# Two of four token tiles of a product-key expert layer, gathered or computed densely

## The chip, the cores and the metric

The kernel runs on one core of a Trainium2 chip. The metric is the device time of one execution in microseconds (us). The profile is one execution taken by the hardware profiler. Its engines: PE is TensorE (matmuls; PEld its weight loads), DVE is VectorE, ACT is ScalarE, POOL is GpSimd, SP is SyncE, which only issues DMAs here. 16 DMA engines serve all queues.

## What is computed

Two transformer blocks over 512 tokens of width 1024, in float32. The first (attention, gated feed-forward) and the front of the second (two recurrences, gates, projections) are not touched. The end of the second is the expert layer, and after it a residual and a norm:

```python
# N_KEYS = 128, N_EXPERTS = 16384, P_HEADS = 8, P_TOPK = 16
q = (xf @ w_pq).reshape(n_tok, P_HEADS, 2, P_DHALF)
s = jnp.einsum('thpd,phkd->thpk', q, sub_keys)
top_s, top_i = lax.top_k(s, P_TOPK)
cand_s = top_s[:, :, 0, :, None] + top_s[:, :, 1, None, :]      # 16 x 16 for each head
cand_i = top_i[:, :, 0, :, None] * N_KEYS + top_i[:, :, 1, None, :]
best_s, pos = lax.top_k(cand_s.reshape(...), P_TOPK)
idx = jnp.take_along_axis(cand_i.reshape(...), pos, axis=-1)     # 8 x 16 experts for each token
gate = jax.nn.softmax(best_s, axis=-1)
...
u = expert_u[it]                                                 # (128 tokens, 128 experts, 1024)
h = gelu(einsum('td,tkd->tk', xt, u))
v = expert_v[it]
y = einsum('tk,tkd->td', gt * h, v)
```

Each token uses 128 of the 16384 experts. An expert is one row of `expert_u` and one of `expert_v`; the kernel holds both side by side in one table `experts` of 16384 rows of 8 KB.

## The kernel before

The 512 tokens are four tiles of 128 (`TT` = 4). A tile has one token in each of the 128 partitions and 128 expert columns (`PAIRS` = 128). All that follows is one long program for each engine; an engine runs its own list in order, and semaphores link the lists.

**Ahead of the experts** (to about 1655 us) SP streams 211 weight chunks of 512 KB through a ring of four (`RING`). ACT makes the upper part of a chunk, POOL or DVE subtracts it from the chunk for the lower part (`lower`, line 2535; `query_weight_low`, line 2493), and PE multiplies three times (`three`, line 526): upper by upper, upper by lower, lower by upper.

**The expert stage** goes over columns in pairs, 64 pairs for each tile, 256 in all.
- POOL gathers a column (`gather`, line 2568): one indirect DMA, whose 128 row numbers are a column of `idxu`, brings 128 rows of 8 KB, one for each token of the tile. There are 8 row buffers for the first 88 columns and 10 later. It waits until PE has used the buffer (`v_used`).
- DVE multiplies the first half of each row by the token's vector and sums it (line 2515, the dot).
- ACT takes the gelu for two columns (line 1870), multiplies by the gate (line 1876) and puts the result on a diagonal (line 1880).
- PE adds diagonal times second half of the rows into two banks of PSUM (lines 1220 and 1242), 512 columns each; each such float32 matmul is two instructions in the trace.
- Beside this DVE finds the experts of later columns in 17 pieces of two heads (`best`, line 2402, in 12 steps spread over pairs by `TOP_AT`), PE makes the scores (`key_scores`), and in tile 0 PE also does the last query projections (`query_half`).
- For each tile at its end: residual on PE, `finish` on ACT, `scale_out` on DVE, a store by SP.

The order of the work is written out by hand: the tables `CHUNK_AT`, `SCORES_AT`, `TOP_AT`, `LOWER_AT` say behind which pair a step stands, the same on every engine.

Of the kernel before, what the change touches and what calls it, by code (L numbers as in the profile page):

```python
# [24 lines left out]
F32 = mybir.dt.float32  # L25
# [16 lines left out]
H = 8  # L42
# [19 lines left out]
UV = 10  # L62
ROWS = 8
# [32 lines left out]
for _name, _w in [("ident", P), ("flip", P), ("ones", P), ("causal", P), ("decay_causal", P), ("level", P * len(LEVELS)),  # L96
                  ("sel", H * P), ("reset", SEQ), ("iota16", TOPK)]:
    CONST[_name] = (_at, _at + _w)
    _at += _w
# [16 lines left out]
def build(nc, xT, weights, params, beta_alpha_w, consts, toeplitz, sinks, keys, final_norm, experts, out):  # L116

    with ExitStack() as ctx:
# [9 lines left out]
        scratch = nc.dram_tensor("toeplitz_rows", [H, TOE], F32, kind="Internal")  # L128

# [27 lines left out]
        at_query_w = ROWS * 2 * D + 2 * PH * NKEYS + PH * SEQ  # L157
        query_w_r, = second_names(("query_w_r", at_arena + at_query_w, QUERY_W * DT, P))
        query_w_r = query_w_r[:, :, :].rearrange("p (c k) m -> p c k m", k=DT)
        ring = sb("ring", [P, RING, DT, P])  # L160
# [3 lines left out]
        con = sb("con", [P, CONST_W])  # L164
        par = sb("par", [P, PARAM_W])
# [74 lines left out]
        def blocks(n):  # L240
# [21 lines left out]
        keys_in = sem("keys_in")  # L262
        h_moved = sem("h_moved")
        toe_out = sem("toe_out")
        bias_in = sem("bias_in")
# [17 lines left out]
        pe_link = sem("pe_link")  # L283
# [26 lines left out]
        conv_in = sem("conv_in")  # L310
# [10 lines left out]
            "dots", "gelu", "coef", "gates_set", "diag", "v_used", "y_ready", "y_act", "y_out", "stored")}  # L321
        uv_in = [sem(f"uv_in{i}") for i in range(UV)]
        uv_first = [sem(f"uv_first{i}") for i in range(8)]
# [52 lines left out]
        at = ROWS * 2 * D  # L376
# [3 lines left out]
        diag = region(at, UV, P); at += UV * P  # L380
        top_v = region(at, 4, TOPK); at += 4 * TOPK
# [13 lines left out]
        h2tok = [gtmp[:, :, :].rearrange("p a b -> p (a b)")[:, 0:D]]  # L395
        h2tok += [ring[:, i, :, :].rearrange("p a b -> p (a b)") for i in range(1, TT)]

        level_at = CONST["level"][0]
        first_rows = [uv[:, 0, :], uv[:, 1, :], uv[:, 2, :], uv[:, 3, :], con[:, level_at:level_at + 2 * D], spare]
        first_rows += [flat_h[:, 0:2 * D], flat_h[:, 2 * D:4 * D]]  # L400
        rows_of = [uv[:, i, :] for i in (4, 5, 6, 7, 0, 1, 2, 3)] + first_rows[4:6]
        UV0 = len(first_rows)
        assert CONST["iota16"][0] >= level_at + 2 * D

# [6 lines left out]
        SCORES_AT = {7: 2, 21: 3, 38: 4, 46: 5, 56: 6}  # L411
        TOKENS_AT = {39: 1, 40: 2, 41: 3}
        SWITCH = 88
        STEPS = 12
        TOP_AT = {}
        for _p, _first, _pairs in ((1, 0, 5), (2, 7, 6), (3, 22, 7), (4, 39, 7), (5, 47, 9), (6, 57, 7)):
# [3 lines left out]
        for n in range(PARTS, NPARTS - 2):  # L420
            for _after, _steps in ((2, (0, 1, 2)), (5, (3, 4, 5)), (8, (6, 7, 8)), (11, (9,)), (14, (10, 11))):
                TOP_AT[n * PART // 2 + _after, 1] = [(n + 3, _i) for _i in _steps]
        GATE_AT = {pair: _p for (pair, _), _steps in TOP_AT.items() for _p, _i in _steps if _i == 8}

        def piece(p):

            n = max(0, p - 1)
            heads = slice(p, p + 1) if p < 2 else slice(0, 2)
            bank = (6, 5)[p] if p < 2 else 6 + n % 2  # L430
            return n // PARTS, n % PARTS, heads, range(2 * heads.start, 2 * heads.stop), bank

        LAST_PAIR = TT * PAIRS // 2 - 1

        def buffer(e):

            n = e - SWITCH
            return (e % UV0, first_rows[e % UV0]) if e < SWITCH else (n % UV, rows_of[n % UV])
# [16 lines left out]
        outb, squares = (w_hi_f[:, i, :, :].rearrange("p a b -> p (a b)") for i in range(2))  # L455
# [8 lines left out]
        def _(sp):  # L464
            sp.wait_ge(x_in[0], 16)
# [2265 lines left out]
```

## Time and profile before

| | |
|---|---|
| median of 3 runs | 2978.86 us (2976.84 to 2979.61) |
| span of the profiled execution | 2980.4 us |
| PE, DVE, ACT, POOL busy | 2634.8, 1693.7, 1119.0, 1017.2 us |
| read from HBM, written | 671.71 MB, 8.45 MB |
| POOL gathers in the span | 512 |

A row of the trace names the line of the kernel, the engine, the operation, and the tile that it writes and those that it reads. A matmul's duration holds its way through the array, so the distance between starts tells the rate and not the duration. Busy time and idle time are per engine; behind an arrow stands what ended the idle time.

### The profile page before, as it was taken

How to read it: one execution, taken by the hardware profiler on the slowest of the kernel's cores; microseconds unless marked ns; L12 is line 12 of the kernel's file. 1: busy time of each engine (PE TensorE's matmuls, PEld its weight loads, DVE VectorE, ACT ScalarE, POOL GpSimd, SP SyncE). 2: the span in 40 equal slices, each digit the busy share in tenths (PEclk: the TensorE clock that was granted, in tenths of full speed). 3: DMA queues.
4: the chain of work that ended last, by engine and by line, in shares of the span. 5: the costliest groups of instructions: out<-in, count | busy, mean ns of one | idle time of the engine just before them, and what ended most of it. 6: DMA issues, size and time to landing. Idle time of an engine off the chain costs nothing.

```text
span 2980.4 us, 31627 instructions
## 1 busy us (share of the span) xinstructions
PE 2634.8 (88%) x11146; PEld 1761.3 (59%) x11146; DVE 1693.7 (57%) x3199; ACT 1119.0 (38%) x2564; POOL 1017.2 (34%) x702
## 2 busy tenths in 40 slices
PE   7998999998998999999999899877777777777776
PEld 6776688885778978889788655333333333333322
DVE  2176444414686432459426677786666666666644
ACT  3255422223676353345634333333222322232222
POOL 3210344442000014443144444444443444444432
PEclk9999999999999999999999999999999999999999
DMA  4111233333320013321234899999999999999997
GB/s 149 51 36 46 75 92 98 99 103 123 135 80 7 1 60 96 99 71 43 97 95 146 352 390 413 420 422 422 421 421 420 421 422 416 416 419 421 412 422 322
DMA packets 118970, 682.02 MB, mean 229 GB/s; under 512 B 16360, under 2 KB 17832, under 8 KB 52400
## 3 DMA queue, kind: packets, MB, share of 16 engines
q0 software_dynamic: 73728, 536.90, 43.5%
q1 hardware_dynamic: 32720, 116.93, 12.4%
q10 hardware_dynamic: 12384, 26.38, 2.5%
q8 instruction: 82, 1.34, 0.2%
q14 instruction: 56, 0.46, 0.0%
HBM read 671.71 MB, written 8.45 MB: 228 GB/s over the span
## 4 chain that ended last, share of the span: by engine, by line
PE 56%; DMA 25%; DVE 9%; ACT 4%; issue 4%; POOL 1%; ACTq 0%; DVEq 0%; PEldq 0%; PEld 0%; POOLq 0%
DMA arena<-in_experts,arena 25%; PE ps L528 12%; PE ps L529 12%; PE ps L530 12%; PE ps L1242 5%; PE ps L1220 5%; DVE arena L2515 3%; PE ps L911 1%; PE ps L950 1%; PE ps L682 1%; ACT coef L1876 1%; PE ps L712 1%; PE ps L1068 1%; PE ps L928 1%; POOL arena L2576 1%
## 5 line engine op out<-in xcount | busy, mean ns | idle before, releaser
L1242 PE MATMUL ps<-arena 128*128 128x512 f32 x1384 | 657.1, 620 | 180.2 <-ACT arena L1880 179.3
L2539 POOL TENSOR_TENSOR ring_r<-ring,w_hi 128x1024 fp32r<-128x1024 f32 x171 | 416.8, 2438 | 1124.7 <-ACT w_hi L1266 1008.0
L2576 POOL DMA_INDIRECT arena<-in_experts,arena x437 | 473.3, 1083 | 592.7 <-PE ps L1242 453.3
L2515 DVE SCALAR_TENSOR_TENSOR arena<-arena,ring 128x1024 f32<-128x1024 f32 x346 | 421.0, 1225 | 314.5 <-DMA arena<-in_experts,arena 312.4
L1242 PEld LDWEIGHTS ps<-arena 128*128 128x128 f32 x1384 | 261.0, 196 | 564.9 <-ACT arena L1880 285.7
L528 PE MATMUL ps<-hi_r,w_hi 128*128 128x512 f32 x1120 | 452.5, 404 | 18.6 <-DVE low_r L2040 6.8
L530 PE MATMUL ps<-hi_r,ring_r 128*128 128x512 f32 x1088 | 426.0, 391 | 0.0
L1870 ACT ACTIVATE hgel<-hdot 128x2 f32<-128x2 f32 (+1 forms) x257 | 52.4, 204 | 798.7 <-DVE arena L2515 770.9
L529 PE MATMUL ps<-slot_r,w_hi 128*128 128x512 f32 x896 | 349.7, 390 | 0.0
L1266 ACT ACTIVATE w_hi<-ring 128x1024 fp32r<-128x1024 f32 x171 | 180.9, 1059 | 433.5 <-PE ps L530 427.5
L528 PEld LDWEIGHTS ps<-hi_r,w_hi 128*128 128x128 f32 x1120 | 211.7, 189 | 77.4 <-issue 26.7
L530 PEld LDWEIGHTS ps<-hi_r,ring_r 128*128 128x128 f32 x1088 | 205.7, 189 | 43.9
L529 PEld LDWEIGHTS ps<-slot_r,w_hi 128*128 128x128 f32 x896 | 168.7, 188 | 39.4 <-issue 6.5
L1220 PE MATMUL ps<-arena 128*128 128x512 f32 x364 | 170.9, 612 | 21.9 <-ACT arena L1880 21.9
L1880 ACT ACTIVATE arena<-con,coef 128x128 f32<-128x128 f32 x512 | 174.2, 388 | 0.1
L2515 DVE SCALAR_TENSOR_TENSOR arena<-arena,gtmp 128x1024 f32<-128x1024 f32 x91 | 111.0, 1224 | 60.7 <-DMA arena<-in_experts,arena 59.7
L529 PE MATMUL ps<-low_r,w_hi 128*128 128x512 f32 x352 | 137.7, 391 | 0.0
L1220 PEld LDWEIGHTS ps<-arena 128*128 128x128 f32 x364 | 69.5, 195 | 110.1 <-issue 75.9
L1876 ACT ACTIVATE coef<-arena,hgel 128x1 f32<-128x1 f32 x512 | 123.2, 288 | 8.5
L1242 PE MATMUL ps<-con,arena 128*128 128x512 f32 x152 | 78.9, 643 | 42.4 <-ACT arena L1880 42.4
L1488 ACT ACTIVATE w_hi<-ring 128x1024 fp32r<-128x1024 f32 x40 | 42.5, 1064 | 164.0 <-PE ps L530 164.0
L2576 POOL DMA_INDIRECT con<-in_experts,arena x53 | 55.0, 1038 | 119.2 <-PE ps L1242 80.2
(386 smaller groups left out, 4265.0 us busy)
## 6 DMA issues: line engine op xcount, KB each, us to landing
ring<-in_weights SPq DMA_DIRECT2D x211, 512.0 KB, 3.6
arena<-in_experts,arena POOLq DMA_INDIRECT x437, 11.2
h_rest<-h_all ACTq DMA_DIRECT2D x2, 2048.0 KB, 8.1
arena<-decay_rows ACTq DMA_DIRECT2D x2, 2048.0 KB, 12.4
arena<-low_rest ACTq DMA_DIRECT2D x2, 2048.0 KB, 10.4
h_all<-in_xT ACTq DMA_DIRECT2D x2, 1056.0 KB, 6.5
h_all<-in_xT ACTq DMA_DIRECT2D x1, 2048.0 KB, 7.9
low_rest<-slot_r ACTq DMA_DIRECT2D x1, 2048.0 KB, 7.5
```

Of the source, the lines that this page charges most:

```text
L528: mm(out, x[0], y[0], start=start, stop=False)
L529: mm(out, x[0], y[1], start=False, stop=False)
L530: return mm(out, x[1], y[0], start=False, stop=stop)
L1220: last = mm(ps[:, half, :], diag[:, at, :], rows_[:, D + half * 512:D + half * 512 + 512], start=e == 0, stop=False)
L1242: last = mm(ps[:, yb + half, :], diag[:, at, :], rows_[:, D + half * 512:D + half * 512 + 512], start=e % PAIRS == 0, stop=e == TT * PAIRS ...
L1266: fn(w_hi[:, n % PAIR], raw, ACT.Copy).then_inc(hi_ready, 1)
L1870: fn(hgel[:, g:g + n], hdot[:, g:g + n], ACT.Gelu).then_inc(s["gelu"], 1)
L1876: fn(coef[:, g + j:g + j + 1], gates[:, t, col:col + 1], ACT.Copy, scale=hgel[:, g + j:g + j + 1]).then_inc(s["coef"], 1)
L1880: fn(diag[:, g + j, :], ident, ACT.Copy, scale=coef[:, g + j:g + j + 1]).then_inc(s["diag"], 1)
L2515: last = v.scalar_tensor_tensor(rows_[:, 0:D], rows_[:, 0:D], 1.0, h2tok[t], ALU.mult, ALU.mult, accum_out=hdot[:, at:at + 1])
L2539: g_.tensor_tensor(low, raw, w_hi[:, n % PAIR].bitcast(F32), ALU.subtract).then_inc(w_ready, 1)
L2576: g_.indirect_dma_start(rows, None, experts, bass.IndirectOffsetOnAxis(ap=idxu[:, t, col:col + 1], axis=0)).then_inc(landed, 16)
```

## The change

Tiles 0 and 1 stay gathered (`GATHERED` = 2). For tiles 2 and 3 (256 tokens, `WIDE`) every expert is computed for every token, with a matrix of gates that is zero where the expert isn't the token's.

- **Gate matrix.** `gate_rows` in HBM, 16384 x 256 float32, 16.8 MB. SP fills it with zeros by one DMA behind weight chunk 119. POOL then adds the gates of tiles 2 and 3 into it, one indirect DMA with an add for each column (`scatter`): 128 single elements; 256 columns in groups of eight (`SCATTER_AT`).
- **Dense steps.** 128 steps of 128 experts. `first_layers`, a copy of `expert_u` laid out for PE, and the second halves of `experts` are streamed as chunks of 512 KB through a ring of six. In step i PE computes the first layer of block i (`dense_first`: 24 matmuls of 256 columns) and the second layer of block i-6 (`dense_second`: 12 of 512 columns, into four banks). ACT makes upper parts and gelus, POOL the lower parts of first-layer chunks (`first_low`), DVE those of second-layer chunks (`second_low`) and of the products gelu times gate (`coef_product`, `coef_low`).
- **Schedule.** Steps 0 to 5 stand in pairs 50 to 63, steps 6 to 127 in pairs 64 to 127 (58 pairs with two steps, six with one), the last six after the last pair. The order of pieces is new: those of tiles 2 and 3 come before those of tile 1, four or five pairs each.
- **Tile 1** adds its rows on DVE (`add_row`) instead of PE, two columns behind the dot. Row buffers: 8 throughout.
- Outputs, residuals and squares move to freed places; some semaphores are merged.

```diff
-UV = 10
-ROWS = 8
+UV = 8
+ROWS = 4
+GATHERED = 2
+DENSE = NEXP // P
+WIDE = (TT - GATHERED) * P
+LAG = 6
+HELD = 8
...
+        DENSE_RING, DENSE_HI, KEPT_G, KEPT_C = 6, 4, 3, 3
...
+        def u_chunk(i):
+            return i if i < LAG else 2 * i - LAG
+        def v_chunk(j):
+            return 2 * j + LAG + 1 if j + LAG < DENSE else DENSE + j
...
+        STEPS_IN = DENSE + LAG
+        DENSE_AT = {50: [0], 53: [1], 56: [2], 62: [3], 63: [4, 5]}
+        for _i in range(LAG, STEPS_IN - LAG):
+            DENSE_AT.setdefault(GATHERED * PAIRS // 4 + (_i - LAG) * (PAIRS // 2) // (DENSE - LAG), []).append(_i)
+        DENSE_LAST = range(STEPS_IN - LAG, STEPS_IN)
...
+        PIECES = [(0, 0), (0, 0), (0, 1), (2, 0), (3, 0), (0, 2), (2, 1), (3, 1), (2, 2), (0, 3), (3, 2), (2, 3), (3, 3),
+                  (1, 0), (1, 1), (1, 2), (1, 3)]
+        PIECE_AT = [None, (0, 5), (7, 4), (11, 4), (15, 4), (21, 4), (25, 4), (29, 4), (33, 4), (38, 4), (42, 4), (46, 4), (50, 4),
+                    (54, 5), (68, 6), (84, 6), (100, 6)]
...
+        SCATTER_AT = {}
+        _next = 0
+        for _p in range(2, len(PIECES)):
+            if PIECES[_p][0] >= GATHERED:
+                _next = max(_next, sum(PIECE_AT[_p]) + 4)
+                for _q in range(4):
+                    SCATTER_AT[_next] = (_p, _q)
+                    _next += 1
...
+        def freed_rows(eng, e):
+            if e < PAIRS:
+                eng.wait_ge(s["v_used"], e + 1)
+            else:
+                eng.wait_ge(s["v_summed"], e - PAIRS + 1)
...
         def _(sp):
+                if first == 0:
+                    sp.wait_ge(keys_zeroed, 2)
+                    sp.dma_start(gate_rows.ap().rearrange("(p n t) o -> p n (t o)", p=P, t=WIDE),
+                                 zeros[:, :].unsqueeze(1).to_broadcast([P, NEXP // P, WIDE])).then_inc(s["rows_zero"], 16)
...
+            def load(m, source):
+                if m >= DENSE_RING:
+                    sp.wait_ge(s["dense_done"], m - DENSE_RING + 1)
+                elif m == RING:
+                    sp.wait_ge(s["x_ready"], 1)
+                sp.dma_start(dense_home(m)[0], source.rearrange("p (k m) -> p k m", m=P)).then_inc(dense_in[m % DENSE_RING], 16)
...
         def _(pe):
+            def dense_first(i):
+                pe.wait_ge(s["u_low"], i + 1)
...
+                if i >= 1:
+                    pe.wait_ge(s["h_taken"], i)
+                w = dense_upper_home(u_chunk(i)), dense_home(u_chunk(i))[1]
+                for k in range(DT):
+                    last = three(ps[:, H_BANK, 0:WIDE], [p[:, k, :] for p in w],
+                                 [dense_x[:, k, :], dense_x[:, DT + k, :]], k == 0, k == DT - 1)
+                last.then_inc(s["dense_done"], 1)
+            def dense_second(j):
+                pe.wait_ge(s["v_low"], j + 1)
+                pe.wait_ge(s["c_low"], j + 1)
...
+                last.then_inc(s["dense_done"], 1)
+            def dense_step(i):
+                if i < DENSE:
+                    dense_first(i)
+                if i >= LAG:
+                    dense_second(i - LAG)
...
         def _(act):
+            def dense_upper(m):
+                act.wait_ge(dense_in[m % DENSE_RING], 16 * (m // DENSE_RING + 1))
+                if m >= DENSE_HI:
+                    act.wait_ge(s["dense_done"], m - DENSE_HI + 1)
+                fn(dense_upper_home(m), dense_home(m)[0], ACT.Copy).then_inc(s["dense_hi"], 1)
+            def coef_upper(j):
+                act.wait_ge(s["c_set"], j + 1)
+                if j >= KEPT_C:
+                    act.wait_ge(s["dense_done"], v_chunk(j - KEPT_C) + 1)
+                fn(coef_r[:, j % KEPT_C, :], held[:, j % HELD, :], ACT.Copy).then_inc(s["c_upper"], 1)
+            def dense_step(i):
+                if 1 <= i <= DENSE:
+                    dense_gelu(i - 1)
+                if 0 <= i + 2 - LAG < DENSE:
+                    coef_upper(i + 2 - LAG)
+                if i + 1 < DENSE:
+                    dense_upper(u_chunk(i + 1))
+                if 0 <= i + 1 - LAG < DENSE:
+                    dense_upper(v_chunk(i + 1 - LAG))
...
         def _(dve):
+            def add_row(e):
+                dve.wait_ge(s["coef"], e + 1)
...
+                    dve.wait_ge(s["v_summed"], e - PAIRS)
+                    v.scalar_tensor_tensor(y_sum, row, coef[:, e % UV:e % UV + 1], y_sum, ALU.mult, ALU.add
+                                           ).then_inc(s["v_summed"], 1)
+            def dense_step(i):
+                if 0 <= i + 3 - LAG < DENSE:
+                    coef_product(i + 3 - LAG)
+                if 0 <= i + 2 - LAG < DENSE:
+                    coef_low(i + 2 - LAG)
+                if 0 <= i + 1 - LAG < DENSE:
+                    second_low(i + 1 - LAG)
...
+                for e in (2 * pair, 2 * pair + 1):
...
+                    last = v.scalar_tensor_tensor(row, row, 1.0, h2tok[t], ALU.mult, ALU.mult, accum_out=hdot[:, at:at + 1])
+                    if e % 2:
+                        last.then_inc(s["dots"], 1)
+                    if e - 2 >= PAIRS:
+                        add_row(e - 2)
...
+                for i in DENSE_AT.get(pair, ()):
+                    dense_step(i)
...
         def _(pool):
+            def gather(e):
+                pool.wait_ge(s["idx_ready"], piece_of(e) + 1)
+                if e >= UV:
+                    freed_rows(pool, e - UV)
...
+            def scatter(p, quarter):
...
+                for col in range(first, first + PART // 4):
+                    g_.indirect_dma_start(gate_rows.ap(), bass.IndirectOffsetOnAxis(ap=idxu[:, t, col:col + 1], axis=0),
+                                          gates[:, t, col:col + 1], None, compute_op=ALU.add).then_inc(sent, 16)
+            def first_low(i):
+                m = u_chunk(i)
+                pool.wait_ge(s["dense_hi"], m + 1)
+                raw, low = dense_home(m)
+                g_.tensor_tensor(low, raw, dense_upper_home(m).bitcast(F32), ALU.subtract).then_inc(s["u_low"], 1)
+            AHEAD = UV // 2
+            for pair in range(GATHERED * PAIRS // 2 + AHEAD):
+                if pair < GATHERED * PAIRS // 2:
+                    for e in (2 * pair, 2 * pair + 1):
...
+                        gather(e)
+                    if pair in SCATTER_AT:
+                        scatter(*SCATTER_AT[pair])
+                if pair - AHEAD == min(DENSE_AT) - 1:
+                    first_low(0)
+                for i in DENSE_AT.get(pair - AHEAD, ()):
+                    if i + 1 < DENSE:
+                        first_low(i + 1)
```

## Rows read from the trace of the kernel before

**Rows 1.** Page, part 2: bytes moved, 40 equal slices of the span.
```profile
GB/s 149 51 36 46 75 92 98 99 103 123 135 80 7 1 60 96 99 71 43 97 95 146 352 390 413 420 422 422 421 421 420 421 422 416 416 419 421 412 422 322
```
**Rows 2.** Windows: tile 0, then tiles 1 to 3; busy us (instructions).
```profile
core 0: us, PE busy (x) PEld busy (x) DVE busy (x) ACT busy (x) POOL busy (x), PEclk, DMA share, GB/s
1655.00:1985.00 330.00, 296.29 (x841) 155.44 (x840) 232.97 (x601) 113.07 (x346) 149.65 (x129) 0.96 0.99 408
1985.00:2952.00 967.00, 743.72 (x1675) 305.58 (x1673) 626.97 (x1483) 287.20 (x1008) 406.26 (x384) 0.97 1.01 419
```
**Rows 3.** Waits, 1655 to 2952 us: who for whom; total, times, longest.
```profile
DVE arena L2515 <- DMA arena<-in_experts,arena: 363.4, 300, 3.4
```
**Rows 4.** Page, part 3: the gathers' queue; and the gathers' time to landing.
```profile
q0 software_dynamic: 73728, 536.90, 43.5%
...
DMA to landing us min/median/max: 8.8/11.2/14.2
```
**Rows 5.** SP's issues, 893 to 1095 us (start, length, count); a large write's landing.
```profile
892.76 199.18 SPq L473 DMA_DIRECT2D ring<-in_weights  x2
...
h_rest<-h_all ACTq DMA_DIRECT2D x2, 2048.0 KB, 8.1
```
**Rows 6.** Timeline of DVE and POOL at the first gathers: start, us, what.
```profile
1654.67 1.23 DVE L2497 TENSOR_TENSOR query_w_r<-arena,w_hi 128x1024 fp32r<-128x1024 f32 x1
...
1654.84 2.04 POOL L2576 DMA_INDIRECT arena<-in_experts,arena  x1 [8.56 <-DVE arena L2471]
...
1660.19 0.94 POOL L2576 DMA_INDIRECT arena<-in_experts,arena  x1 [0.30 <-issue]
1661.44 0.94 POOL L2576 DMA_INDIRECT con<-in_experts,arena  x1 [0.30 <-issue]
...
1662.48 1.23 DVE L2515 SCALAR_TENSOR_TENSOR arena<-arena,gtmp 128x1024 f32<-128x1024 f32 x1 [3.40 <-DMA arena<-in_experts,arena]
```
**Rows 7.** Windows of line 2515, the dots, alone: DVE busy us (instructions).
```profile
1985.00:2952.00 967.00, 468.14 (x766) 0.97 1.01 419
```
**Rows 8.** Timeline of PE, 256-column matmuls: the first and last of 47.
```profile
1318.17 0.28 PE L529 MATMUL ps<-ring_r,hi_r 128*128 128x256 f32 x1
...
1323.68 0.28 PE L530 MATMUL ps<-w_hi,slot_r 128*128 128x256 f32 x1
```
**Rows 9.** Windows: 60 us of 512-column matmuls, columns as in rows 2.
```profile
1500.00:1560.00 60.00, 60.00 (x266) 49.69 (x265) 10.04 (x7) 18.27 (x26) 26.43 (x11) 1.00 0.31 96
```
**Rows 10.** Durations, min/median/max in ns by line; and one group's mean.
```profile
L1266 ACT ACTIVATE w_hi<-ring x171: 1037/1062/1066, 14.4 to 1831.5; 128x1024 fp32r<-128x1024 f32 x171
...
L1648 ACT ACTIVATE h_all<-ps 128x256 f32<-128x256 f32 x48 | 18.5, 385 | 24.2 <-PE ps L911 24.2
...
L2539 POOL TENSOR_TENSOR ring_r<-ring,w_hi x171: 2339/2391/3152, 15.5 to 1643.9; 128x1024 fp32r<-128x1024 f32 x171
...
L2497 DVE TENSOR_TENSOR ring_r<-ring,w_hi x8: 1219/1222/1222, 1698.6 to 1833.8; 128x1024 fp32r<-128x1024 f32 x8
```
**Rows 11.** Timeline of DVE: a 256-wide product four times, two dots.
```profile
2307.08 1.43 DVE L2461 TENSOR_TENSOR arena<-arena 128x256 f32<-128x256 f32 x4
2308.55 1.23 DVE L2515 SCALAR_TENSOR_TENSOR arena<-arena,ring 128x1024 f32<-128x1024 f32 x1
...
2309.70 1.22 DVE L2515 SCALAR_TENSOR_TENSOR arena<-arena,ring 128x1024 f32<-128x1024 f32 x1
```
**Rows 12.** Timeline of POOL and DVE where both start a two-input operation.
```profile
1407.72 2.36 POOL L2564 TENSOR_TENSOR h_all<-arena 128x1024 f32<-128x1024 f32 x1 [4.49 <-ACT arena L1769]
...
1407.76 3.40 DVE L2317 TENSOR_TENSOR ring_r<-ring,w_hi 128x1024 fp32r<-128x1024 f32 x1
1411.08 1.21 DVE L2330 TENSOR_TENSOR h_all<-arena 128x1024 f32<-128x1024 f32 x1
```
**Rows 13.** Timeline of PE behind two gaps; windows of PE (busy, clock, DMA).
```profile
2299.43 9.87 PE L1242 MATMUL ps<-arena 128*128 128x512 f32 x16 [4.17 <-ACT arena L1880]
...
2461.63 3.47 PE L1242 MATMUL ps<-con,arena 128*128 128x512 f32 x4 [4.17 <-ACT arena L1880]
2464.89 9.00 PE L1242 MATMUL ps<-arena 128*128 128x512 f32 x20
...
2461.60:2464.90 3.30, 3.27 (x5) 0.56 1.00 417
```
**Rows 14.** Timeline of ACT: the table load ahead of the last norm.
```profile
2972.44 1.28 ACT L1308 ACT_TABLE_LOAD   x1
```

More of the change, by code:

```diff
@@ L464, in _, with store @@
         def _(sp):
+            def store(t):
+                for half in range(2):
+                    sp.wait_ge(s["y_out"], 2 * t + half + 1)
+                    sp.dma_start(out[t * P:(t + 1) * P, half * 512:half * 512 + 512].rearrange("p (a b) -> p a b", b=P),
+                                 outs[t][:, 4 * half:4 * half + 4, :]).then_inc(s["stored"], 16)
             sp.wait_ge(x_in[0], 16)
@@ L496, in _ @@
+            for t in range(1, TT):
+                store(t)
+            sp.wait_ge(s["stored"], 32 * TT)
         @block.tensor
@@ L1204, in _ @@
             pe.wait_ge(s["tok_out"], 2)
[L1205 to L1208 removed]
+            for pair in range(GATHERED * PAIRS // 2):
                 if pair in HALF_AT:
@@ L1211, in _ @@
                 if pair in SCORES_AT:
[L1212 removed]
+                    pe.wait_ge(evac, TILE["pq"] + 4 * PIECES[SCORES_AT[pair]][1] + 4)
                     key_scores(SCORES_AT[pair])
[L1214 to L1222 removed]
@@ new lines, in _ @@
+                if pair == TOKENS_AT:
+                    by_tokens(1, 4)
+                if pair == ROOTS_AT:
+                    root_rows()
+                if pair < PAIRS // 2:
+                    for e in (2 * pair, 2 * pair + 1):
+                        pe.wait_ge(s["diag"], e + 1)
+                        for half in range(2):
+                            last = mm(ps[:, half, :], diag[:, e % UV, :], rows_of[e % UV][:, D + half * 512:D + half * 512 + 512],
+                                      start=e == 0, stop=False)
+                        last.then_inc(s["v_used"], 1)
@@ L2524, in _ @@
                     best(p, step)
-                if t >= 1 and of_tile == 9:
-                    scale_out(t - 1)
-            scale_out(TT - 1)
+                if pair == ROOTS_AT + 1:
+                    scale_x()
+                    lower_x()
+                for i in DENSE_AT.get(pair, ()):
+                    dense_step(i)
+            for i in DENSE_LAST:
+                if i == DENSE_LAST[0]:
+                    for e in range(GATHERED * PAIRS - 2, GATHERED * PAIRS):
+                        add_row(e)
+                dense_step(i)
+            for t in range(GATHERED, TT):
+                scale_out(t)
         @block.gpsimd
```

447 lines of the change are left out of this document (259 added, 188 removed).

## The prediction

> **What bounds the kernel now.** I read the time line of bytes first, then two windows, then the waits, then single instructions. In the bytes per slice [rows 1] the kernel has two halves: up to slice 22 (1639 us) at most 149 GB/s, and, two slices on, 412 to 422 until the last one. The windows [rows 2] say the same: from the first gather at 1655 us to the last at 2952 us the DMA engines are busy 0.99 and 1.01 of the time, and no compute engine is. In the waits [rows 3] DVE, which takes each gathered row block first, waits for the gather 363 us. Transfers bound this half: 512 gathers and 536.9 MB [rows 4] at 419 GB/s. Tile 0 (128 gathers, 64 pairs) took 330 us, 5.16 us a pair; tiles 1 to 3 took 967 us. The diff touches this half, so I cost tile 0 ("stage 0") and everything after it ("stage 1") anew and leave the 1655 us ahead as they are.
>
> **Bytes.** Two tiles stay gathered (268 MB), the tables are streamed once (134 MB), the gate matrix is read back (17 MB): 419 MB, 996 us at 421 GB/s. If bytes stayed the bound that would save 301 us. The zero fill of 17 MB is issued behind weight chunk 119; on SP's queue the three later loads stand behind it, and then none is issued for 199 us [rows 5]. A 2 MB write took 8.1 us [rows 5], eight of them 65 us, and twice that with rows a quarter as long still fits. I cost it at nothing; uncovered it would be 65 to 130 us.
>
> **Stage 0: GpSimd gets 256 scatters.** They stand in 32 of the 64 pairs (19 to 26, 33 to 44, 50 to 61), eight in each behind that pair's two gathers. No row shows a scatter. 
>
> The Trainium skill (SBUF — State Buffer, "Who interferes with whom") infers that such a DVE instruction takes only the read half of the port it shares with GpSimd and leaves descriptor generation alone. By that rule a start would cost 1.25 us and the total would be 50 us lower; the 2.04 us row speaks against it.
>
> In 23 other pairs (7 to 18, 27 to 32, 45 to 49) a top-k piece is packed into four pairs where before it had six to nine. A piece costs DVE about 15 us: in the second window DVE's 627 us less the dots' 468 leaves 159 us, for ten pieces and three output scalings [rows 2, 7]. A pair is then 2.3 for two dots, 3.8 for its quarter of a piece, 0.7 for weight subtractions and waits: 6.8 us, 156 us in all. The nine pairs left go at 5.16 us (46 us). Four early subtractions on GpSimd add 10 us. Stage 0: 448 + 156 + 46 + 10 = 660 us instead of 330; bounds 600 and 820.
>
> **Stage 1: prices.** It has 64 pairs of tile 1 and 122 dense steps, two to a pair but for six pairs. A step:
> - TensorE, `dense_first`: 24 matmuls of 256 columns, one every 0.12 us (5.51 us for 46 starts) [rows 8], 2.9 us; `dense_second`: 12 of 512 columns, one every 0.226 us (266 in 60 us) [rows 9], 2.7 us. Together 5.6.
> - ACT: two upper parts of 1.06 us and one 256-wide copy, 0.38 [rows 10], behind a gelu: 2.5 us from the point at which TensorE is done with the step before.
> - GpSimd: one subtraction of 2.39 us [rows 10].
> - DVE: two 256-wide products of 0.36 and a subtraction of 1.22 whose place in the line is 1.15 [rows 10, 11].
> Each pair adds four passes over 1024 columns on DVE (two dots, two `add_row`), one start every 1.15 us [rows 11], 4.6 us.
>
> The first limit is the port: a DVE instruction with two SBUF inputs and a GpSimd subtraction don't overlap. At 1407.7 us both start, GpSimd takes 2.36 us as alone, and DVE's 1.21 us become 3.40 [rows 12]. Per pair that is 4.6 + 2 x 1.87 + 2 x 2.39 = 13.1 us, more than TensorE's 11.2 or the bytes' 10.6 (4.46 MB).
>
> The second limit I take to bind: **a loop through four engines**. GpSimd's gather for pair P waits until DVE has done `add_row(2P-8)` and `(2P-7)`. An `add_row` runs two experts behind its dot, so that is in DVE's pair P-3. Behind these gathers, in the same queue, stand the subtractions of `DENSE_AT[P-4]`, one step further each. Call the steps of DVE's pair r `a` and `b`: step b of pair r-1 and step a of pair r can start on TensorE only after DVE's additions in pair r. DVE's own step b of pair r needs ACT's upper part of a second-layer chunk, and that buffer (four upper parts, three coefficient slots) is free only when TensorE has ended step a of pair r. Then comes pair r+1. Around once:
> - DVE, two dots and two additions: 4.6
> - GpSimd, last gather 0.94 + 0.30 + subtraction 2.39 + a hop: 3.8
> - TensorE, two steps: 11.2 + drain 0.3 = 11.5
> - TensorE's clock: 2.2. It has been idle 12 us by then. After a gap of 4.17 us, at a granted clock of 0.56 of its full 2.4 GHz, four matmuls took 3.47 us, 0.87 each, and the next twenty 0.45 [rows 13], 1.7 us lost; with 16 in 9.87 us behind another such gap, 2.8 us [rows 13]. I take the middle; ends are 0 and 11 (all at 1.2 GHz, the lower of its two levels).
> - ACT: 2.6; DVE's product and subtraction: 1.3
> Sum 26.0 us for two steps, 20.4 where a pair has one. The last gather is for pair 127, so the loop holds in pairs 65 to 124: 54 x 26.0 + 6 x 20.4 = 1526 us. The four pairs outside go at the port's 14 us (56). Four top-k pieces run in this stage; the half of each placed between the two dots lies on the loop, 30 us. Stage 1: 1612 us. The gathers of tile 1 (2.5 us each) and the streams are hidden in this.
>
> **The end.** Six steps with only a second layer, about 3.8 us each (TensorE 2.7, or ACT and DVE one after the other 3.0, and hops), 23 us; then two `finish` where before the stretch from the last table load to the end was 8 us [rows 14]: 12 us. 35 us, in place of the same 8 and the last tile's rest.
>
> **Sum.** 1655 + 660 + 8 (first landing: 1654.8 to 1662.5 [rows 6]) + 1612 + 35 = 3970 us, against a span of 2980.4. The median of the runs, 2978.9, lies 1.5 us under that span, so 3968; I say 3970.
>
> **Rivals.**
> 1. *The loop does not close*, because a wait that I put on it is met early: the port then sets stage 1, 64 x 14 us less the six single steps, 870 to 915 us, and the time is 1663 + 660 + 915 + 35 = 3273 us. For it: every other dependency has three steps of slack. Against: the order in GpSimd's queue is in the diff.
> 2. *Bytes stay the bound*, the other side: GpSimd's and DVE's new work lies beside the transfers as most of the old work did. Then it is 1663 + 996 + 35 = 2694 us. It needs a pair of tile 1 within 10.6 us and a scatter pair within about 5; from a scatter of 0.5 us a start and a subtraction that does not hold the port on, it decides. Against it are [rows 6, 12].
> 3. *The scatters are slow in the queue*, not in their issue: they add into memory element by element, on the queue of the gathers. No row shows such a transfer. The first gather was taken 5.6 us after its issue ended [rows 6], 2.5 us of it bytes (1.05 MB at 419 GB/s); if a scatter held the queue for the other 3.1 us, a scatter pair would be 8 x 3.1 + 2 x 2.5 = 30 us and the time 3970 + 500 = 4470. The Trainium skill (DMA: Bandwidth & Descriptors, "Specifications" and "Latency and other measured facts") has transfers under 512 B done as read-modify-write and a round trip to HBM of at least 0.8 us; eight in turn in each engine would be 6.4 us a scatter, an estimate from that page, and the time about 5300.
> 4. *The tables are not hidden by the change as described*: the dense tiles wait for their loads (six chunks of ring). A load is issued three steps ahead, which is 39 us in a loop of 26 us a pair and 21 us at the port's 14; with some 11 us to land, as a gather [rows 4], and 7 us for its upper part, its lower part and the step itself it adds nothing to the first and at most some 100 us to rival 1.
>
> **How the numbers follow.** The loop: 0.72, 3970, its own range 3790 (scatter 1.25 us, no clock loss) to 4280 (scatter 2.0 us and 2 us more a turn). Rival 1 with 4: 0.13, 3270 to 3400. Rival 3: 0.08. Rival 2: 0.05. Something between (both limits in part): 0.02. A range of 3270 to 4280 leaves rivals 2 and 3 and the loop's own tails out, under 2 in 10. About 0.2% is what a measurement of this kernel can tell from no change. Faster 0.05, the same 0.01, slower 0.94.
>
> **What would show it.** GpSimd 14 us a pair and nearly full in pairs with scatters, the byte rate there under 200 GB/s; a stage 1 with about 26 us between the same line's first instructions of two pairs; TensorE idle about half of it, waiting for GpSimd's subtraction, and GpSimd waiting for DVE; the clock under 0.9; DMA under half busy. I am wrong if TensorE runs two steps without a gap of some 10 us, or if a scatter's issue is far from 1.4 us.

## The result and the profile after

The changed kernel takes 4133.77 us (median of 4 runs, 4130.45 to 4136.47) and the kernel before, run beside it, 2979.24 us (2976.84 to 2979.86): 1.387 times as long (1.385 to 1.389). Forecast were 3970 us, slower. The direction, the range and the mechanism of the later half held; 164 us of the later time were not in the sum. The profiled execution has a span of 4134.3 us.

First the page's slices of 103 us each: busy tenths of the engines, TensorE's granted clock, the DMA engines, and the bytes.

```profile
span 4134.3 us, 39161 instructions
...
PE   8989999968999999974534335554555554554557
...
DVE  2564432665324943673635313443344334433335
...
POOL 3113443000044424458687872222222222222222
PEclk9999999989999999996767667777777777777778
DMA  3112233360023123874656456455554555554554
GB/s 124 41 49 79 96 97 96 143 209 15 26 93 97 50 89 97 320 244 108 198 143 188 122 144 225 155 172 184 166 180 161 174 182 168 173 167 168 184 169 133
```

In [rows 1] the later half of the kernel moved 412 to 422 GB/s. Now no slice behind 1860 us holds more than 225, and no engine is full: GpSimd (POOL) is at 6 to 8 tenths up to 2480 us, and from there to the last slice every compute engine is at 5 tenths or less, the DMA engines are at 6 or less and the clock mostly at 7. The two windows answer to [rows 2]: the stretch of tile 0, and that from the first dot of tile 1 to the last pair. Columns are busy us and instructions of each engine, the granted clock, the DMA engines' share, and GB/s.

```profile
1695.00:2467.00 772.00, 388.64 (x974) 200.65 (x972) 353.88 (x1123) 143.07 (x386) 568.22 (x389) 0.74 0.59 177
2505.00:4093.00 1588.00, 830.57 (x4424) 749.24 (x4425) 627.48 (x945) 381.47 (x689) 407.22 (x241) 0.75 0.52 171
```

Tile 0 took 330 us before and 772 now, with GpSimd busy 568 of them. In the second window TensorE works 831 of 1588 us. What the engines wait for there (us in total, times, longest):

```profile
DVE coef_r L2717 <- ACT coef_r L2004: 760.0, 114, 14.6
ACT arena L1997 <- PE ps L642: 601.0, 112, 12.1
POOL arena L2826 <- DVE arena L2685: 568.3, 68, 20.2
...
PE ps L640 <- POOL ring_r L2852: 497.5, 41, 15.1
```

That is a ring: DVE waits for ACT, ACT for TensorE, TensorE for GpSimd's lower part (L2852), GpSimd's gather (L2826) for DVE's `add_row` (L2685). In [rows 3] the first wait was DVE for a DMA; no DMA stands in this one.

**One turn of the ring**, from the timeline of DVE, GpSimd, TensorE and ACT (start, duration, what it did, in brackets the idle time before it and who ended it).

```profile
3017.00 1.22 DVE L2755 SCALAR_TENSOR_TENSOR arena<-arena 128x1024 f32<-128x1024 f32 x1
...
3021.41 1.28 DVE L2685 SCALAR_TENSOR_TENSOR arena<-h_all,coef,arena 128x1024 f32<-128x1024 f32 x1
...
3043.79 1.22 DVE L2755 SCALAR_TENSOR_TENSOR arena<-arena 128x1024 f32<-128x1024 f32 x1
```

```profile
3020.20 0.95 POOL L2826 DMA_INDIRECT h_all<-in_experts,arena  x1 [19.02 <-DVE arena L2685]
3023.47 0.94 POOL L2826 DMA_INDIRECT h_all<-in_experts,arena  x1 [2.31 <-DVE arena L2685]
3024.42 2.35 POOL L2852 TENSOR_TENSOR more_r<-arena,more_r 128x1024 fp32r<-128x1024 f32 x1
```

```profile
3026.82 0.58 PE L640 MATMUL ps<-dense_x,more_r 128*128 128x256 f32 x1 [13.40 <-POOL more_r L2852]
...
3030.40 0.41 PE L641 MATMUL ps<-dense_x,more_r 128*128 128x256 f32 x1
3030.62 0.41 PE L642 MATMUL ps<-dense_x,more_r 128*128 128x256 f32 x1
...
3031.03 0.28 PE L641 MATMUL ps<-dense_x,more_r 128*128 128x256 f32 x1
3031.15 0.28 PE L642 MATMUL ps<-dense_x,more_r 128*128 128x256 f32 x1
```

```profile
3040.25 0.42 ACT L2004 ACTIVATE coef_r<-arena 128x256 fp32r<-128x256 f32 x1 [2.42 <-PE ps L642]
3040.62 2.00 ACT L1990 ACTIVATE w_hi<-arena 128x1024 fp32r<-128x1024 f32 x2
```

From 3017.00 to 3043.79 are 26.8 us, against 26.0 forecast. Link by link: DVE's two dots and two additions 5.7 (forecast 4.6; 0.9 of it a piece of the top-k that stands between the dots in this pair), GpSimd 4.1 (3.8), TensorE with its clock 13.4 (13.7), ACT 2.4 (2.6), DVE's subtraction 1.1 (1.3). TensorE starts after 13.4 us of idleness at one matmul every 0.21 us, at a granted clock of 0.50 (1.2 GHz), and goes over to one every 0.12 us at 3031.0, at 1.00 (2.4 GHz). The 18 slower starts lose 1.7 us in a turn, where 2.2 stood in the sum. The windows of TensorE (us, busy, granted clock, DMA engines' share, GB/s):

```profile
3026.80:3030.80 4.00, 3.98 (x18) 0.50 0.36 150
3031.10:3040.00 8.90, 8.90 (x54) 1.00 0.58 174
```

Over all pairs from 65 to 124 the dots come 25.64 us apart on average (19.7 to 29.3); the forecast's 54 times 26.0 and 6 times 20.4 make 25.4, and 25.9 with its 30 us of top-k pieces.

Where the 164 us went, by the times of the same instructions: the first gather came at 1695.3 us and not at 1654.8 [rows 6] (+40.5); the stretch from there to the first gather of tile 1 lasted 772.5 us and not 660 (+112.5); the first dot of tile 1 came 37.0 us after its gather and not 8 (+29.0); the rest took 1629.5 us and not 1647 (-17.5).

### The profile page after: what moved, and what is told of

Its sections match the earlier page's. It is cut to its first block, busy times and chain, and to the rows that moved or that the text cites. A ratio compares the mean times of both kernels' runs of the same rounds, so it can differ in the third digit from the quotient of the medians.

```text
span 4134.3 us, 39161 instructions
## 1 busy us (share of the span) xinstructions
PE 2852.5 (69%) x14208; PEld 2286.5 (55%) x14208; DVE 1835.1 (44%) x3206; ACT 1258.6 (30%) x2306; POOL 1452.1 (35%) x832
## 3 DMA queue, kind: packets, MB, share of 16 engines
q1 hardware_dynamic: 111040, 284.73, 21.7%
## 4 chain that ended last, share of the span: by engine, by line
PE 55%; POOL 16%; DVE 11%; issue 10%; ACT 5%; DMA 3%; ACTq 0%; SPq 0%; DVEq 0%; POOLq 0%; PEldq 0%; PEld 0%
PE ps L640 15%; PE ps L641 15%; PE ps L642 15%; POOL gate_rows L2844 10%; DVE arena L2685 3%; POOL ring_r L2852 2%; POOL arena L2826 2%; ACT more_r L1990 2%; PE ps L1374 1%; DVE arena L2755 1%; ACT w_hi L1990 1%; DMA ring<-in_weights 1%; DMA arena<-gate_rows 1%; POOL more_r L2852 1%; PE ps L1023 1%
## 5 line engine op out<-in xcount | busy, mean ns | idle before, releaser
L640 PE MATMUL ps<-dense_x,w_hi 128*128 128x256 f32 x520 | 187.4, 360 | 464.5 <-POOL ring_r L2852 318.9
L640 PE MATMUL ps<-hi_r,w_hi 128*128 128x512 f32 x1120 | 452.4, 404 | 18.6 <-DVE low_r L2223 7.1
L2844 POOL DMA_INDIRECT gate_rows<-arena x256 | 423.8, 1656 | 77.9 <-issue 76.9
L640 PE MATMUL ps<-dense_x,more_r 128*128 128x256 f32 x504 | 174.8, 347 | 383.8 <-POOL ring_r L2852 254.7
L2826 POOL DMA_INDIRECT arena<-in_experts,arena x160 | 164.5, 1028 | 692.7 <-DVE arena L2685 568.3
L640 PEld LDWEIGHTS ps<-dense_x,w_hi 128*128 128x128 f32 x520 | 134.2, 258 | 481.7 <-POOL ring_r L2852 329.4
L640 PEld LDWEIGHTS ps<-dense_x,more_r 128*128 128x128 f32 x504 | 124.4, 247 | 398.4 <-POOL ring_r L2852 263.5
L1374 PE MATMUL ps<-arena 128*128 128x512 f32 x320 | 189.6, 742 | 166.7 <-ACT arena L2050 166.7
L2041 ACT ACTIVATE hgel<-hdot 128x2 f32<-128x2 f32 x128 | 26.0, 203 | 809.4 <-DVE arena L2755 577.6
L1997 ACT ACTIVATE arena<-ps 128x256 f32<-128x256 f32 x128 | 49.0, 383 | 621.6 <-PE ps L642 621.6
L642 PE MATMUL ps<-dense_x,ring_r 128*128 128x256 f32 x688 | 234.8, 341 | 0.0
L1374 PEld LDWEIGHTS ps<-arena 128*128 128x128 f32 x320 | 76.1, 245 | 269.4 <-ACT arena L2050 177.4
L2826 POOL DMA_INDIRECT h_all<-in_experts,arena x64 | 69.6, 1087 | 320.8 <-DVE arena L2685 286.2
## 6 DMA issues: line engine op xcount, KB each, us to landing
gate_rows<-zeros SPq DMA_DIRECT2D x1, 16384.0 KB, 51.6
```

The source lines that it names most:

```text
L640: mm(out, x[0], y[0], start=start, stop=False)
L642: return mm(out, x[1], y[0], start=False, stop=stop)
L1374: last = mm(ps[:, half, :], diag[:, e % UV, :], rows_of[e % UV][:, D + half * 512:D + half * 512 + 512], start=e == 0, stop=False)
L2826: g_.indirect_dma_start(rows_of[e % UV], None, experts, bass.IndirectOffsetOnAxis(ap=idxu[:, t, col:col + 1], axis=0)).then_inc(uv_in[e % ...
L2844: g_.indirect_dma_start(gate_rows.ap(), bass.IndirectOffsetOnAxis(ap=idxu[:, t, col:col + 1], axis=0), gates[:, t, col:col + 1], None, com ...
```

## The experiments

Each is the changed kernel with the edit shown, and a single run unless said otherwise. The diffs show the lines that matter; three dots stand for what is left out.

**The zero fill, moved.** It stands behind the issue of weight chunk 122, ahead of the wait for the next.

```diff
...
+                        if j == 3:
+                            sp.wait_ge(keys_zeroed, 2)
+                            sp.dma_start(gate_rows..., zeros...).then_inc(s["rows_zero"], 16)
+                        sp.wait_ge(chunk_done, first * RING + j + 1)
...
-                if first == 0:
-                    sp.wait_ge(keys_zeroed, 2)
-                    sp.dma_start(gate_rows..., zeros...).then_inc(s["rows_zero"], 16)
```

> The changed kernel with one thing moved: the 16.8 MB zero fill stands on SP's queue behind weight chunk 122, the last one ahead of the long gap, and no longer ahead of chunk 120. Theory: the 40.5 us by which the first gather is late (1695.3 us against 1654.8) are the wait of ACT's upper part for chunk 120, which stood behind the fill; ACT prepares one chunk ahead and in order, so the gap between the issues of SP does not cover it. Then the first gather is at 1657 to 1662 us and the total at 4094 to 4100 us. Rival: it is the fill's bytes and not its place in the queue, so whatever stands behind it in time pays: the first gather stays at 1690 to 1696 us and the total at 4130 or above.

Measured: 4091.5 us, the first gather at 1650.2 us, both a few us below what was expected. In the changed kernel the waits from 870 to 1140 us have the first two lines; in this one they are gone, and the longest wait that is left (third line) stood at 412.9 us in the kernel before:

```profile
PE ps L976 <- ACT arena L1675: 35.7, 1, 35.7
ACT w_hi L1400 <- DMA ring<-in_weights: 34.6, 1, 34.6
```

```profile
POOL ring_r L2797 <- ACT w_hi L1406: 414.9, 11, 197.7
ACT arena L1805 <- PE ps L1046: 32.4, 35, 2.7
```

So the fill itself is hidden, its place was not. The fill took 51.6 us (some 325 GB/s), and chunk 120 behind it landed late. The gap of 199 us on SP [rows 5] is a time in which no *buffer* comes free; ACT takes the upper part of the next chunk long before, in order with its attention work, and TensorE waited 35.7 us for that. (In the runs with the fill in its old place the first gather lay between 1685.6 and 1695.3 us, so against the 1654.8 us of the kernel before the price is 31 to 41 us.)

**Scatters without the add.**

```diff
-                                          gates[:, t, col:col + 1], None, compute_op=ALU.add).then_inc(sent, 16)
+                                          gates[:, t, col:col + 1], None).then_inc(sent, 16)
```

> The changed kernel with the scatters writing instead of adding (an expert that a token has in two heads then keeps one gate only, so that part of the sum is left out). A scatter is 1.56 us on GpSimd and starts every 1.88 us; a gather is 0.94 and 1.25. Theory A, the add makes the issue longer: without it a scatter is 0.94 to 1.0 us, starts every 1.25 to 1.3 us, the 32 pairs with scatters lose 8 x 0.6 us each and the total falls by 130 to 160 us, to 3975 to 4005 us. Theory B, it is the shape (128 rows of one element that are written at scattered places), not the add: 1.56 us stays and the total is 4125 to 4140 us.

Measured: 4004.8 us. The rows (duration in ns and time to landing in us: min, median, max) are of the changed kernel and of this one:

```profile
L2844 POOL DMA_INDIRECT gate_rows<-arena x256: 1553/1564/2605, 1815.6 to 2460.9; - x128
...
DMA to landing us min/median/max: 2.9/3.1/7.5
```

```profile
L2844 POOL DMA_INDIRECT gate_rows<-arena x256: 965/990/2017, 1810.8 to 2328.0; - x128
...
DMA to landing us min/median/max: 2.1/3.2/7.0
```

Theory A holds: the add costs GpSimd 0.57 us a scatter. A pair with scatters takes 14.6 us without it and 18.6 with it, from one pair's first gather to the next one's on average over the 32 pairs (13.9 and 18.3 in the four pairs from 40 on, 55.7 and 73.2 us together); 14.0 was forecast from the gather's price. The transfers land 3.1 and 3.2 us after the start of their issue with and without the add: the memory side is not the difference.

**No scatters at all.**

```diff
-                    if pair in SCATTER_AT:
-                        scatter(*SCATTER_AT[pair])
+                    if pair == min(SCATTER_AT):
+                        pool.wait_ge(s["rows_zero"], 16)
...
```

SP then waits for the zero fill alone before it reads the gate matrix.

> The changed kernel without the 256 scatters (the gate matrix stays zero, so tiles 2 and 3 get nothing from their experts); all else is there, the read of the gate matrix too. Theory: GpSimd's scatters alone set the 32 pairs that hold them (18.2 us each); without them these pairs are held by the packed top-k pieces on DVE, 5.8 to 6.8 us as the others, and the stretch from the first gather to the first gather of tile 1 falls from 772 us to 370 to 435 us; the total is 3730 to 3800 us. Rival: DVE's part of these pairs or TensorE's queries hold them at 9 us and more; then the stretch is above 500 us.

Measured: 3762.2 us; tile 0's stretch is 414.8 us, 6.5 us a pair. Its window (columns as above):

```profile
1693.00:2107.00 414.00, 328.82 (x962) 176.54 (x961) 360.59 (x1123) 143.19 (x386) 157.00 (x133) 0.93 0.88 341
```

DVE is busy 361 of 414 us, and it was busy 354 of 772 with the scatters. So the scatters cost 358 us of the stretch. The other 85 us over the 330 of before go with the top-k pieces packed into it (DVE was busy 233 us there before [rows 2]); what the first dense steps and their loads add was not separated, and the DMA engines, at 0.88, are not far behind DVE.

**Lower parts one pair earlier.** GpSimd's subtractions stand behind the gathers for the pair three ahead, not four.

```diff
-                for i in DENSE_AT.get(pair - AHEAD, ()):
+                for i in DENSE_AT.get(pair - AHEAD + 1, ()):
```

> The changed kernel with one thing moved: the lower parts of the first-layer chunks stand one pair earlier in GpSimd's list, behind the gathers for the pair three ahead instead of four ahead. Theory (the loop through DVE's additions, GpSimd, TensorE and ACT sets 25.6 us a pair): the loop now spans two pairs for one turn of about 26 us, 13 us a pair, and the next limit, the port that DVE and GpSimd share, sets 13 to 15 us a pair; dots of the pairs 65 to 124 come 13 to 16 us apart, the wait ahead of the first dot of tile 1 falls from 37 to some 10 us, and the total is 3400 to 3560 us. Rival: TensorE's work at its lower clock, the streams or the transfers set the pace; then the pairs stay at 23 to 26 us and the total at 3980 to 4140 us.

Measured: 3611.9 us, 522 us less; 17.1 us a pair. The direction is that of the theory, but the pairs miss its 13 to 16 us and the gap before tile 1's first dot stays at 31.7 us. Something else came up ahead of the port. ACT's timeline shows it:

```profile
3043.86 0.20 ACT L2041 ACTIVATE hgel<-hdot 128x2 f32<-128x2 f32 x1 [7.22 <-DVE arena L2755]
3044.09 0.48 ACT L2045 ACTIVATE coef<-arena,hgel 128x1 f32<-128x1 f32 x2
3044.48 0.36 ACT L1997 ACTIVATE arena<-ps 128x256 f32<-128x256 f32 x1
```

ACT takes a pair's dots (L2041) ahead of that pair's dense steps and waits 7 us for DVE; the gelu of the dense step (L1997), without which TensorE can't start its next first layer, stands behind it and waited for nothing of its own. A second ring, through ACT's list.

**Additions in their own pair.** The same ring as first, cut at another link.

```diff
-                    if e - 2 >= PAIRS:
-                        add_row(e - 2)
+                    if e % 2 and e >= PAIRS:
+                        add_row(e - 1)
+                        add_row(e)
```

The two additions behind the last pair move with it.

> The changed kernel with one thing moved, at another link of the loop than the move of the lower parts: DVE adds a pair's two rows behind that pair's own two dots and no longer two columns later. If the loop runs through these additions, the gathers for a pair are released one pair earlier, and this alone must give what moving the lower parts one pair forward gave: there 25.6 us a pair became 17.1. Here the two dots stand side by side, so ACT gets them 1.2 us sooner, and DVE waits some 1.2 us for the coefficients instead: 15.5 to 18 us a pair, total 3540 to 3680 us. Rival: the lower parts were late for another reason (ACT's upper parts, the buffers), and the additions are not a link; then the pairs stay at 24 to 26 us and the total at 4080 to 4140 us.

Measured: 3522.9 us, 15.6 us a pair. The ring does run through `add_row`: undoing that lag alone gave 611 us. It is 1.5 us a pair faster than the move above. Two things differ, and they were not separated: ACT has its two dots sooner, as expected, and DVE's subtraction (`second_low`) meets GpSimd's less often, 1.92 us on average over pairs 68 to 124 against 2.78 there.

**ACT's order.** Lower parts one pair earlier, and in tile 1 the gelu and the coefficients behind the dense steps. These lines of ACT become a function, `coefficients`.

```diff
...
+                if t == 0:
+                    coefficients()
...
                 for i in DENSE_AT.get(pair, ()):
                     dense_step(i)
+                if t:
+                    coefficients()
```

> The changed kernel with the lower parts one pair earlier, and besides, in tile 1, ACT's gelu and coefficients of a pair's dots behind the dense steps of that pair instead of ahead of them. With the lower parts alone the pairs took 17.1 us: ACT waited 365 us for DVE's dots, and TensorE behind that for ACT's gelu. Theory: that is a loop of its own (DVE's dots, ACT's gelu, TensorE's two steps, ACT's upper part, DVE's subtraction, next dots), and without it the port shared by DVE and GpSimd or TensorE's own 11.2 us sets the pace: 12.5 to 15 us a pair, total 3340 to 3490 us. Rival: the 17 us are TensorE, ACT and DVE within the dense steps themselves; then the pairs stay at 16 to 17.5 us and the total at 3550 to 3620 us.

**The same without GpSimd's subtraction** in the dense steps; TensorE multiplies by the upper part in the lower part's place.

```diff
-                w = dense_upper_home(u_chunk(i)), dense_home(u_chunk(i))[1]
+                w = dense_upper_home(u_chunk(i)), dense_upper_home(u_chunk(i))
...
-                g_.tensor_tensor(low, raw, dense_upper_home(m).bitcast(F32), ALU.subtract).then_inc(s["u_low"], 1)
+                g_.memset(zeros[:, P + i:P + i + 1], 0.0).then_inc(s["u_low"], 1)
```

> As the kernel with the lower parts one pair earlier and ACT's coefficients behind the dense steps, but GpSimd's subtraction in each dense step is left out (a write of one column stands in its place, and TensorE multiplies by the upper part twice, so the lower part of the first layer is missing from the sum). It takes 4.8 us a pair of the shared port and of GpSimd away. If the port is the last limit, DVE's subtraction falls from 2.5 to 3.1 us to 1.22 us and the pairs come to TensorE's own 11.2 to 12.3 us, total 3250 to 3350 us. If not, the pairs stay within 0.5 us of those of the kernel that keeps the subtraction.

Measured: 3427.3 us and 14.3 us a pair with the subtraction, 3309.2 us and 12.4 (median 11.6) without. The windows over pairs 68 to 124, of the kernel with it and of the one without:

```profile
2547.00:3349.00 802.00, 664.35 (x3917) 595.40 (x3916) 724.83 (x863) 333.65 (x612) 404.78 (x219) 0.92 0.85 307
```

```profile
2540.00:3235.00 695.00, 638.14 (x3924) 573.57 (x3923) 511.86 (x863) 335.89 (x613) 143.58 (x219) 0.96 0.95 355
```

With the subtraction DVE is the busiest engine, 725 of 802 us, and part of that is the port it shares with GpSimd. In the kernel that has it, one GpSimd subtraction and the one on DVE that meets it, with the next, which meets none:

```profile
2903.43 2.41 POOL L2857 TENSOR_TENSOR ring_r<-ring,w_hi 128x1024 fp32r<-128x1024 f32 x1
```

```profile
2903.11 3.82 DVE L2730 TENSOR_TENSOR ring_r<-ring,w_hi 128x1024 fp32r<-128x1024 f32 x1 [0.74 <-ACT w_hi L1990]
...
2910.76 1.21 DVE L2730 TENSOR_TENSOR more_r<-arena,more_r 128x1024 fp32r<-128x1024 f32 x1
```

DVE's 1.21 us become 3.82 beside GpSimd's 2.41, as in [rows 12]. Without GpSimd's subtraction the same line of DVE takes 1.22 us on average and not 1.87, DVE falls by 213 us for the same 863 instructions, and the DMA engines are nearly full, at 0.95. The granted clock is back at 0.96.

That the port stretches DVE's work is shown by this; that it alone sets the 14.3 us is not. The edit also takes 2.4 us out of the first ring. That ring now has two pairs for a turn, an estimated 13 us a pair from its 26, and TensorE still waited 121 of the 802 us for GpSimd's subtraction. And in the chain of work that ended last the largest single piece is in both kernels the time to the landing of a gate block, 16.0% of the stretch with the subtraction and 21.7% without. SP issues these blocks in one list with loads that wait for TensorE. No run here moves that link.

**The gate rows first.** SP reads three blocks of the gate matrix one behind the other.

```diff
-                    sp.dma_start(g_rows[j % KEPT_G], ...
+                    for r in range(KEPT_G) if j == 0 else (j,) if j >= KEPT_G else ():
+                        sp.dma_start(g_rows[r % KEPT_G], ...
```

> The changed kernel with the first three blocks of the gate matrix read one behind the other, ahead of the loads that stood between them on SP's queue. In the changed kernel the first dot of tile 1 comes 37.0 us after its gather, where I predicted 8; DVE waits 16.6 us of that for the third block of gates, which landed 36 us after its issue, while 18 gathers and six loads shared 390 to 430 GB/s. Theory: the late block is the last thing that DVE waits for there; with it early, ACT's upper part of the first second-layer chunk (done at 2493.8 us) is next, the first dot comes 26 to 30 us after its gather, and the total falls by 5 to 12 us, to 4121 to 4129 us. Rival: the row gathers of tile 1 or the loads are just as late; then the gap stays at 35 to 38 us and the total at 4132 to 4137 us.

Measured: 4120.2 us; tile 1's first dot comes 27.9 us after its gather, not 37.0. In the changed kernel DVE had waited so:

```profile
2503.03 0.42 DVE L2712 TENSOR_TENSOR arena<-arena 128x256 f32<-128x256 f32 x1 [16.60 <-DMA arena<-gate_rows]
```

The 9.1 us are this edit's; in the changed kernel and the three others that keep the scatters and the place of the lower parts the gap was 37.0 to 37.3 us. The other 4.5 us of the total are not: in this run tile 1's first gather was 8 us earlier, for the start of the expert stage was. The rest of the gap falls into the filling of the dense pipeline. Its gate blocks and second-layer loads stand on SP's queue behind the wait for the last scatter:

```profile
SPq L582 <- DMA gate_rows<-arena: 289.3, 1, 289.3
```

That wait is not all of it: without scatters, where these loads are issued from 1990 us on, the gap was still 21.9 us.

**Three moves together**, four runs: the fill, the lower parts, ACT's order, each with the diff shown above.

> The changed kernel with three moves together: the zero fill behind weight chunk 122, the lower parts one pair earlier, ACT's coefficients of tile 1 behind the dense steps. One by one they gave 42 us, 522 us and another 185 us. Theory: the first lies ahead of the expert stage and the others in it, so the gains add: 4134 - 42 - 522 - 185 = 3385 us, between 3370 and 3400, 1.13 to 1.14 times the kernel before: still slower, since the stretch of tile 0 keeps its 770 us and the pairs of tile 1 their 14 us. Rival: an earlier start moves the scatters against the zero fill or the transfers, and part of the 42 us is lost: 3400 to 3430 us.

Measured: 3407.3 us (3403.9 to 3410.3), 1.143 times the kernel before (1.141 to 1.145). The gains did not add up; 22 us are missing against 3385, and the cause named as the rival is not the main one. Against the kernel without the fill's move the first gather came 32.8 us sooner, not 42, which is no more than the 10 us by which it varies from run to run, and the stretch of tile 0 lost 2.9 us. The largest part stands elsewhere: from the first to the last pair's dot it took 906.6 us and not 895.9. DVE waited longer for gate blocks there, 53.7 us against 41.7 in windows of 830 us; why is open. No run came below the kernel before; the shortest, 3309.2 us, leaves a part of the sum out.

## Why the forecast held, and where it was off

- **Zero fill, "I cost it at nothing".** Mis-sized: 31 to 41 us. The step that failed is the cover: a gap between SP's issues was read as time in which nobody needs a load. The wait that counts is ACT's, one chunk ahead.
- **Scatter, 1.40 us a start.** Mis-sized: 1.88 (1.56 and 0.30 behind it), inside the bounds of 1.25 and 2.0. The nearest row, the gather, has no add; the add is the difference, as shown. A pair with scatters took 18.6 us and not 14.0, together 147 us more; the other 32 pairs took 178 us and not 212. The forecast's upper bound of 820 us for this stage does not follow from 2.0 us a start, which gives 852; the 772 measured lie within either.
- **GpSimd sets a pair with scatters.** Right: without them the stretch is 358 us shorter.
- **First landing, 8 us.** Wrong by 29: the hand-over is not one landing but the start of a pipeline of six steps, whose gate blocks and second-layer loads are issued behind the last scatter. 9 us were the third gate block, and without scatters 15 us of the 37 were gone; the rest was not separated.
- **The loop, 26.0 us for two steps.** Right as to its links (moved at the subtractions or at the additions, the pairs fall to 17.1 and 15.6 us), its size (25.64 us measured, 25.9 forecast with the top-k pieces) and nearly in its parts.
- **Rival 1, the port, 14 us a pair.** Not what bound the changed kernel, but one of the limits behind the two rings: 14.3 us a pair with both loosened, 12.4 (11.6 in the median) once the subtraction was gone, not separated there from the first ring's own 13 and from the gate blocks. I had said that every other dependency has three steps of slack; ACT's gelu behind the dots has not, and its ring set 17.1, with DVE's subtraction in it at 2.78 us on average instead of 1.22.
- **Rival 2, bytes.** Not reached: the DMA engines were at half of their time behind 2505 us, and at 0.95 only where both rings were loosened and GpSimd's subtraction was gone.
- **Rival 3, scatters that hold the queue.** Did not happen. A scatter landed 3.1 us after its issue while the next started after 1.88, so they overlap; a gather behind eight of them was taken by DVE 5.7 us after its start, the first gather of the kernel before 7.6 us after its own [rows 6]. The Trainium skill (DMA: Bandwidth & Descriptors, "Specifications") has transfers under 512 B done as read-modify-write; if the scatters are, it cost nothing here that the issue did not hide. The gather, and DVE taking it:

```profile
2121.45 1.00 POOL L2826 DMA_INDIRECT arena<-in_experts,arena  x1 [0.30 <-issue]
```

```profile
2127.13 1.23 DVE L2755 SCALAR_TENSOR_TENSOR arena<-arena,gtmp 128x1024 f32<-128x1024 f32 x1 [12.31 <-DMA arena<-in_experts,arena]
```

- **Rival 4, loads.** No wait of the second window's first ones is for a load; in the kernel that took the subtraction away DVE did wait, for gate blocks.

In the earlier half the fill, the scatters and the landing were all too low, each a cover or a price taken at the kind end; the 34 us by which the other pairs were costed too high made up for part of it. In the later half little cancelled: with the top-k pieces the loop's 60 pairs took 1540 us and not 1556, and what is left 90 and not 91.

## What to carry to other kernels

Write the in-order lists of the engines side by side and follow one buffer around: a step that is put behind a gather inherits all that the gather waits for, and moving it by one place was worth 522 us here. When such a ring is opened, look for the next one before counting on the next resource. And a transfer is hidden only if the *first* consumer behind it on its queue, in that consumer's own order, is late anyway.

## What was not expected of the hardware

- An indirect DMA that adds holds GpSimd 1.56 us for 128 single elements, one that writes 0.97 to 0.99, a gather of 128 rows of 8 KB 0.94; each is followed by 0.30 us.
- The scatter too is stretched by a DVE instruction with two SBUF inputs that is still running when it starts: 2.36 us where the neighbours that meet none take 1.56.

```profile
2130.09 1.56 POOL L2844 DMA_INDIRECT gate_rows<-arena  x1 [0.30 <-issue]
2131.95 2.36 POOL L2844 DMA_INDIRECT gate_rows<-arena  x1 [0.30 <-issue]
2134.62 1.56 POOL L2844 DMA_INDIRECT gate_rows<-arena  x1 [0.30 <-issue]
```

```profile
2131.66 1.23 DVE L2755 SCALAR_TENSOR_TENSOR arena<-arena,gtmp 128x1024 f32<-128x1024 f32 x1
```

Of the 256 scatters, 53 started while a dot was running. They took the longer the less of the dot was over: 2.35 us when it had begun 0.3 us before, 2.11 at 0.55, 1.91 at 0.75, 1.56 at 1.15. The 66 that were running when a dot began took 1.55 to 1.63 us. The Trainium skill (SBUF — State Buffer, "Who interferes with whom") infers that a `tensor_tensor` leaves descriptor generation alone. The 2.04 us of [rows 6], beside a `TENSOR_TENSOR`, speak against it; these rows show the same beside the dot. They do not tell whether the descriptors wait or the reading of the row numbers from SBUF. The mean of all 256 is 1.66 us, so it is worth 256 times 0.09, some 24 us over the stage.
